# Filling the forgetting-gate operand with one memset, and contracting it over 4 partitions instead of 64

**Trace summary.** One profiled execution on the slowest core, in us unless ns is written; L12 is line 12 of the kernel. 1 busy time (PEld: TensorE's weight loads), 2 busy tenths in 40 slices (PEclk: granted clock), 3 DMA queues, 4 the chain that ended last, 5 costly groups with the idle time before them and its releaser, 6 DMA issues.

```text
span 1446.4 us, 18511 instructions
## 1 busy us (share of the span) xinstructions
PE 1384.6 (96%) x7259; PEld 1153.9 (80%) x7259; DVE 1083.9 (75%) x1508; ACT 723.2 (50%) x1011; POOL 152.4 (11%) x217
## 2 busy tenths in 40 slices
PE   2899998999989999999999999999999999999998
PEld 1688988999968888776788887788887777788886
DVE  5877976999888999667678888788887656576444
ACT  3564455444574333666644435634437766743432
POOL 1111100111001221001011110011130100000000
PEclk9999999999999999999999999999999999999999
DMA  9877764888759998441578887689874631485561
GB/s 349 272 239 236 239 204 154 311 279 289 257 167 356 336 351 298 166 151 59 174 254 303 294 297 249 204 311 309 292 250 146 208 117 59 161 272 179 176 196 65
DMA packets 189290, 333.63 MB, mean 231 GB/s; under 512 B 8851, under 2 KB 132479, under 8 KB 188181
## 3 DMA queue, kind: packets, MB, share of 16 engines
q1 hardware_dynamic: 161392, 236.02, 48.6%
q0 software_dynamic: 27232, 96.21, 19.6%
q10 hardware_dynamic: 580, 0.23, 0.1%
HBM read 331.27 MB, written 1.15 MB: 230 GB/s over the span
## 4 chain that ended last, share of the span: by engine, by line
PE 85%; DVE 7%; ACT 4%; issue 2%; DMA 2%; SPq 0%; ACTq 0%; DVEq 0%
PE bank L1529 10%; PE bank L1531 10%; PE bank L1530 10%; PE bank L1492 8%; PE bank L1494 8%; PE bank L1493 8%; PE bank L1424 4%; PE bank L1426 4%; PE bank L1425 4%; DVE lo L998 3%; PE bank L1660 3%; PE bank L1662 2%; PE bank L1661 2%; PE bank L1736 1%; DMA V<-in_ada_w 1%
## 5 line engine op out<-in xcount | busy, mean ns | idle before, releaser
L998 DVE TENSOR_TENSOR lo<-raw,hi 128x2048 fp32r<-128x2048 f32 x215 | 490.9, 2287 | 86.0 <-ACT hi L557 85.7
L557 ACT ACTIVATE hi<-raw 128x2048 fp32r<-128x2048 f32 x215 | 405.7, 1910 | 20.0 <-DMA raw<-in_w_out 12.4
L1529 PE MATMUL bank<-hi,h_hi 128*128 128x512 f32 x704 | 278.1, 395 | 3.6 <-DVE lo L998 2.0
L1531 PE MATMUL bank<-hi,h_lo 128*128 128x512 f32 x704 | 274.6, 390 | 0.0
L1530 PE MATMUL bank<-lo,h_hi 128*128 128x512 f32 x704 | 274.1, 389 | 0.0
L1492 PE MATMUL bank<-hi,o_hi 128*128 128x512 f32 x504 | 203.7, 404 | 11.1 <-DVE lo L998 9.0
L1494 PE MATMUL bank<-hi,o_lo 128*128 128x512 f32 x504 | 197.2, 391 | 0.0
L1493 PE MATMUL bank<-lo,o_hi 128*128 128x512 f32 x504 | 196.6, 390 | 0.0
L669 ACT ACTIVATE KT<-bank 128x256 f32<-128x256 f32 x88 | 33.8, 384 | 313.6 <-PE bank L1531 313.5
L1529 PEld LDWEIGHTS bank<-hi,h_hi 128*128 128x128 f32 x704 | 132.2, 188 | 33.4 <-DVE lo L998 3.9
L1531 PEld LDWEIGHTS bank<-hi,h_lo 128*128 128x128 f32 x704 | 132.1, 188 | 28.1
(11 more groups left out here) (216 smaller groups left out, 1984.1 us busy)
## 6 DMA issues: line engine op xcount, KB each, us to landing
raw<-in_ffn_w SPq DMA_DIRECT2D x176, 512.0 KB, 5.3
ada<-in_ada_w POOLq DMA_DIRECT2D x100, 512.0 KB, 5.9
raw<-in_ffn_w SPq DMA_DIRECT2D x44, 1024.0 KB, 6.1
V<-in_ada_w POOLq DMA_DIRECT2D x76, 512.0 KB, 6.2
raw<-in_w_up SPq DMA_DIRECT2D x22, 1024.0 KB, 6.1
raw<-in_w_in SPq DMA_DIRECT2D x16, 1024.0 KB, 8.0
raw<-in_fox_w_in SPq DMA_DIRECT2D x12, 1024.0 KB, 5.1
raw<-in_w_down SPq DMA_DIRECT2D x11, 1024.0 KB, 5.1
```

Source lines behind the costliest of these rows:

```text
L557: nc.scalar.activation(hi[:, n % NS, :], raw[:, n % NS, :], ACT.Copy).then_inc(hi_ready, 1)
L998: nc.vector.tensor_tensor(lo[:, n % NS, :], raw[:, n % NS, :], hi[:, n % NS, :].bitcast(F32), ALU.subtract).then_inc(lo_ready, 1)
L1529: mm(bank[:, :], xk_hi, wh[:, i, :], start=k == 0, stop=False, skip_group_check=True)
L1531: ins = mm(bank[:, :], xk_lo, wh[:, i, :], start=False, stop=k == KD - 1, skip_group_check=True)
```

**Starting point.**

- time, median of 3: 1448.16 us (1446.8 to 1448.78)
- time of the profiled execution: 1448.16 us
- its span: 1446.4 us
- TensorE (PE) busy: 1384.6 us, 96%
- VectorE (DVE) busy: 1083.9 us, 75%
- ScalarE (ACT) busy: 723.2 us, 50%
- GpSimd (POOL) busy: 152.4 us, 11%
- PE in the chain that ended last: 85%

**Computes.**

```python
def fox_mixer(h, w_in, w_out, b_f, q_g, k_g):
    ...
    log_f = jax.nn.log_sigmoid(fl.astype(jnp.float32) + b_f.astype(jnp.float32))
    F = jnp.transpose(jnp.cumsum(log_f, axis=1), (0, 2, 1))
    ...
        s = jnp.einsum('bqhd,bkhd->bhqk', qb, k).astype(jnp.float32)
        s = s + Fq[..., None] - F[:, :, None, :]
        s = jnp.where(kpos[None, :] <= qpos[:, None], s, -jnp.inf)
        p = jax.nn.softmax(s, axis=-1)
        return jnp.einsum('bhqk,bkhd->bqhd', p.astype(v.dtype), v)
```

**Modification.** One memset of ones over partitions 0 to 67 takes the place of three (zeros over all 128 partitions, then ones over partitions 0 to 3, and over 64 to 67), with one wait instead of two. The matmul of `f_rows` contracts over its 4 used partitions instead of 64.

```diff
                 pool.wait_ge(am_done, HEAD0[6])
-                nc.gpsimd.memset(f_rows[:, :, :].bitcast(F32), 0.0).then_inc(rows_ones, 1)
+                nc.gpsimd.memset(f_rows[0:68, :, :].bitcast(F32), 1.0).then_inc(rows_ones, 1)
                 pool.wait_ge(rows_ones, 1)
-                nc.gpsimd.memset(f_rows[0:4, :, :].bitcast(F32), 1.0).then_inc(rows_ones, 1)
-                nc.gpsimd.memset(f_rows[HD:HD + 4, :, :].bitcast(F32), 1.0).then_inc(rows_ones, 1)
-                pool.wait_ge(rows_ones, 3)
                 pool.wait_ge(nft_ready, 4)
...
-                f_q, f_k = f_rows[row:row + HD, 8 + h // 2, :], f_rows[row:row + HD, h // 2, :]
+                f_q, f_k = f_rows[row:row + 4, 8 + h // 2, :], f_rows[row:row + 4, h // 2, :]
                 mm(L[:, 0:P], q[:, 0:P], k[:, 0:P], start=True, stop=False, skip_group_check=True)
                 mm(L[:, 0:P], f_q[:, 0:P], f_k[:, 0:P], start=False, stop=True, skip_group_check=True)
                 mm(L[:, P:384], q[:, P:T], k, start=False, stop=False, skip_group_check=True)
                 mm(L[:, P:384], f_q[:, P:T], f_k, start=False, stop=True, skip_group_check=True).then_inc(qk_done, 1)
```

**Estimate beforehand.** TensorE was taken to set the pace where the change acts. Memsets at 0 us and matmuls at 0 us summed to 0 us from 1448.16 us; the forecast was 1448.1 us, range 1446.0 to 1450.8 us.

**After the run.** The kernel now needs 0.6% more time.

| | before | after |
|---|---|---|
| time, median | 1448.47 us (1446.8 to 1448.82) | 1456.46 us (1455.17 to 1458.55) |
| span of the profiled execution | 1446.4 us | 1454.0 us |
| TensorE busy | 1384.6 us | 1391.6 us |
| VectorE busy | 1083.9 us | 1084.1 us |
| GpSimd busy | 152.4 us | 144.8 us |

The ratio is 1.006, with an interval of 1.0046 to 1.0075: 8.0 us slower. VectorE does the same work in the same time, GpSimd has lost 7.6 us of memsets, and TensorE is busy for 7.0 us longer.

A forecast was written before the change was run, and what follows sets the result against it.

The forecast's parts named there:

- The memsets give 0 us: On GpSimd, one memset for three makes it ready some 7 us sooner, only lengthening its wait for F: 0 us.
- A matmul's time goes with its columns, so fewer rows give 0 us: 32 f_rows matmuls on TensorE's chain: columns and dtype unchanged, only contracted partitions fall from 64 to 4: 0 us.
- The rival named for the slower side: On TensorE, matmuls of differing row shape can't overlap: 48 new changes at 0.11 us, 5.3 us, to 1453.5 us; chance 0.13.

**Why the prediction was wrong: a row shape unlike its neighbours' costs TensorE its overlapped weight loads.**

The main cause of the 8.0 us is the contraction over 4 partitions, and in it the change of row shape between neighbouring matmuls. In what follows, each time of a run stands beside that of the kernel before on the same chip. With the one memset kept and the matmul put back to 64 partitions, the kernel took 1447.47 us beside 1447.26 us, and with only the matmul changed, to 40 partitions, 1448.46 us beside 1447.26 us; over 32 partitions it took 1458.64 us beside 1448.38 us. So 40 rows run in the same shape as 64, 32 and 4 share another, and only the crossing costs. Three crossings a head are new (q/k to f_rows, back, and to f_rows again), and in most heads the logits take 1.61 us instead of 1.08 us on TensorE's chain. In the first two heads, whose logits directly follow each other, the crossings also end an overlap: on different halves of the partitions the two heads ran side by side in 1.40 us, and they take 3.20 us now. This pair also speaks against the reading that other partitions, and not another shape, cost time: from one half to the other, at the same 64 rows, nothing was lost.

**"The memsets give 0 us" was right.** GpSimd saved 7.6 us and waited 64.2 us for the rows of F instead of 56.9 us. The run with that part alone measured a ratio of 1.0002 (0.9993 to 1.0012).

**"A matmul's time goes with its columns, so fewer rows give 0 us" is the step that failed.** It put what the 32 f_rows matmuls and their neighbours would cost more at nothing; it was 8.5 us on TensorE's chain. The instruction itself hardly changed: a weight load took 181 ns instead of 188, a matmul 322 ns instead of 302. What changed is how neighbours overlap. The time of a matmul on a busy TensorE is the distance from its start to the next one's, and that depends on whether the next weights are loaded while it streams. With equal row shapes an f_rows matmul held the chain for 0.06 us; behind one change of shape it held it for 0.25 us, with no other change. The Trainium skill, page TensorEngine Tiling (Array Packing), says in its section Key Properties: "Changing tiling mode (not just tile) drains the TensorE". Its section Available Configurations lists shapes of 128, 64 and 32 rows. The traces agree with both as far as they show it: 40 partitions behaved as 64, 4 partitions as 32, and each crossing delayed the load behind it, by 0.19 us where one stood alone.

**The rival named for the slower side had the right mechanism and too small a price.** That rival was that a matmul of another row shape than its neighbour can't overlap it. It counted the three new changes of shape a head rightly, 48 in all (49 in the trace, as the first two heads follow each other), but priced each at 0.11 us. The price came from the busy times of two projection matmuls, 0.50 us behind an f_rows matmul of another shape and 0.39 us behind one of their own. Busy times of pipelined matmuls overlap, so their difference isn't the delay. Measured, the three changes cost 0.53 us a head, 0.18 us each. That 16 x 0.53 us is also 8.5 us is chance: 13 heads lost 6.9 us, the first two 1.8 us together because they no longer overlap, and the twelfth gained 0.2 us, as TensorE had stood idle for 0.6 us behind its logits. The rival's sum, 5.3 us, knew neither of the last two. The trace of before could have shown this: the f_rows matmul of 128 columns was followed by a q/k matmul of its own shape 0.14 us later (1170.37 to 1170.51), while the one of 256 columns was followed by a projection of another shape 0.39 us later (1170.81 to 1171.20), with PEld idle for 0.23 us. Twice the columns don't explain almost three times the distance.

**The chance was too small as well.** The rival was given 0.13, because the sum was thought to rest on columns alone. A boundary of the same kind stood in the rows already, and TensorE was busy for 40.00 of 40.00 us from 1150 to 1190 us, so nothing there could hide such a delay. The one pause that did hide some, 0.6 us long, came later.

**A matmul over few partitions isn't slow by itself.** With its two f_rows matmuls of a head put side by side the changed kernel took 1450.57 us beside 1447.26 us: one new change a head in most heads, 3.3 us. The same order over 64 partitions took 1447.90 us beside 1448.38 us. Over all 128 partitions, a larger shape than the neighbours', the kernel took 1453.70 us beside 1447.26 us. So a change of shape costs towards more rows as towards fewer.

The sums over the heads, 8.5 us for the changed kernel and 3.4 us with its f_rows matmuls side by side, differ from the measured 8.0 and 3.3 us by less than the intervals. That the delay is a full emptying of the array isn't shown by itself; the traces show only that the load starts late, and behind which neighbours.

**What to carry to other kernels.**

Leave a small contraction in the row shape of the matmuls around it, padded with zeros if need be: 40 or 64 partitions cost nothing here, and 32 or 4 cost 0.53 us for a group of four matmuls, and 1.80 us for two such groups that had overlapped. Where shapes must differ, put matmuls of one shape together, so that each run of them is entered once. On a TensorE that hardly rests, read the distance between the starts of neighbours, and the idle time on the weight loader, instead of an instruction's busy time.

**What the runs showed of the hardware that was not expected.**

- A change of row shape costs the same towards more rows as towards fewer: the first f_rows matmul held the chain for 0.25 us with 4 partitions and 0.26 us with 128, beside 0.06 us with 64.
- Two heads whose logits directly follow each other, one on partitions 0 to 63 and the other on 64 to 127, took 1.40 us together in the kernel before, where one head alone took 1.08 us, and 1.41 us with f_rows matmuls over 40 partitions. With f_rows matmuls over 4 or over 128 partitions between them they ran one behind the other, in 3.20 and 3.13 us. No run puts two heads of the same half next to each other, so that the halves are what allows the overlap is not shown.
- The weight load hardly depends on its rows: 181 ns over 4 or 32 partitions, 188 ns over 64, 186 ns over 128. The Trainium skill, page TensorE: Matmul & The Clock Gate, section Step-by-step: what each phase is for, says that its time goes with the columns and not with the rows, and these numbers agree with it.
- In the profiled execution over 32 partitions the granted clock was 0.50 in each microsecond from 1156 to 1159 us, early in the attention, which is the lower level of 1.2 GHz, and 0.79 in the next. TensorE had been busy for all of the 12.00 us ahead, from 1144 us on. Busy us by stretch for PE, PEld, DVE, ACT and POOL, then clock, DMA share and GB/s:

```profile
1156.00:1160.00 4.00, 4.00 (x12) 3.11 (x11) 2.50 (x8) 3.96 (x10) 0.00 (x0) 0.57 0.35 135
```

  There its projection matmuls started 0.43 us apart instead of 0.23 us. The changed kernel has a clock of 1.00 in the same stretch. From the second head's first f_rows matmul to the third's it took 8.16 us, where the changed kernel took 6.59 us, 1.6 us lost. No other profiled execution shows a lower clock in the attention, and its cause is open.
